# Counting larger rivals to choose two experts, and a router product in four column groups

## The chip, the cores and the metric

The kernel runs on one core of a Trainium2 chip. The metric is device time in microseconds, the median of several runs. A core has TensorE for matrix products, VectorE and ScalarE for elementwise work, GpSimd for a few elementwise operations and for transfers by index, and SyncE (SP), which issues the other transfers. In the rows, PE is TensorE, PEld its loads of the stationary operand, DVE is VectorE, ACT is ScalarE and POOL is GpSimd; a q behind a name (POOLq, SPq) is the engine's instruction queue. The engines run side by side and are ordered by semaphores.

## What is computed

Two layers, each with four sequence mixers (block attention, a state-space mixer, an mLSTM and a latent attention) and a mixture of experts, over 512 tokens of width 1024. The change touches the expert routing most:

```python
def hier_moe(x, w_group, b_group, w_router, b_router, w_gate, w_up, w_down):
    t = x.reshape(bsz * s, d)
    g_prob = jax.nn.softmax((t @ w_group).astype(F32) + b_group.astype(F32), axis=-1)
    g_w, g_idx = lax.top_k(g_prob, 1)
    e_logits = ((t @ w_router).astype(F32) + b_router.astype(F32)).reshape(n_tok, N_EXPERT_GROUPS, EXPERTS_PER_GROUP)
    idx = jnp.broadcast_to(g_idx[:, :, None], (n_tok, 1, EXPERTS_PER_GROUP))
    e_logits = jnp.take_along_axis(e_logits, idx, axis=1)[:, 0]
    e_w, e_idx = lax.top_k(jax.nn.softmax(e_logits, axis=-1), TOP_K_IN_GROUP)
    e_w = e_w / jnp.sum(e_w, axis=-1, keepdims=True)
    expert_id = g_idx * EXPERTS_PER_GROUP + e_idx
    ...
```

So each token picks the best of four groups by the first 4 of 20 router logits, and the two best of that group's four experts by the other 16. Ties go to the lower number.

## The kernel before

After a short setup, each of two layers runs `mixers` and `moe`; `final_norm` closes.

`mixers` follows a list written out by hand in `schedule()`. Each engine walks the list and issues its own part of each step, so the list sets the order within every engine's queue. Step `proj` is a projection of 128 columns with weights split into a high and a low part (three products for each of 8 slices of 128 rows): ScalarE writes the high part (`hi`), GpSimd the low part (line 1108), TensorE multiplies (the matmul helper is line 431), ScalarE copies the result out (`raw`), and for ten of the projections VectorE does a causal convolution (lines 897 and 900) and ScalarE a SiLU (`silu`). ScalarE's part of `proj` also makes the weights of two projections ahead, so whatever ScalarE waits for in between holds them back. `gates_b` is a chain of VectorE scans for the gate rows (lines 917 to 933); `gates_c` is one Exp on ScalarE over four rows that this chain ends with (`rows2`, line 761), and `gate_cols` a transpose of the other rows. `ssd_a`, `ssd_b` and `ml_a`, `ml_b` are the state-space and mLSTM heads; `decays` (lines 780 and 782) are ScalarE exponentials in them. `projT` of `mv0` and `mv1` are the mLSTM value projections.

`moe` first routes all tokens, then loops over 16 experts. In `route_and_experts` TensorE transposes the normalised tokens (line 1284) into eight banks, ScalarE and VectorE copy four banks each into `h2T`, and TensorE multiplies the router's weights `w_rt`, 20 columns in eight slices of 128 rows, into 20 partitions of one bank (line 1290; the matmul helper of this block is line 1280). ScalarE copies that out (`logitsT`, line 1377) and TensorE transposes it back in four pieces (line 1294). VectorE adds the bias (line 1437), finds the first maximum of the groups (`first_max`, five dependent operations), selects the group's four logits in seven operations (lines 1460 to 1465), finds the first and second maximum in the same way, and writes `chosen` (eight products, line 1474) and their sum `either` (line 1477). TensorE turns `either` into running counts (`places`), VectorE into each token's row in its expert (`place`, lines 1481 and 1483). For each expert VectorE compares `place` with a ramp (`match`, line 1490), TensorE turns the matches into token numbers, VectorE writes them (`idx`, line 1498), and GpSimd gathers 128 tokens by index from the copy `h2` in device memory (line 1271, tile `xe`). Three gathers go ahead of the loop. Then TensorE transposes the gathered tokens (line 1320) and runs gate and up products (`gu_hi`, `gu_lo`), VectorE multiplies the gate (line 1572), and the down product follows.

SP issues the router's weights, the store of `h2` (2 MB) and the weights of two experts (3 MB each), then waits for the first gather (`xe_in[0]`) and the router product before it loads two more. ScalarE makes the high part of the expert weights (line 1383), VectorE the low part (line 1511). After the loop each engine reads a count and branches (lines 1181 and 1182; an expert with more than 128 tokens would run another pass), meets the others at a barrier (line 1191), and `combine` gathers the results by index (line 1696), which waits for nothing but its place in GpSimd's queue.

Of the kernel before, what the change touches and what calls it, by code (L numbers as in the profile page):

```python
# [24 lines left out]
P = 128  # L25
D = 1024
# [130 lines left out]
def build(nc, A, known):  # L157
# [3 lines left out]
    with top:  # L161
# [10 lines left out]
        order_bf = sb(top, "order_bf", [P, 2, P], BF16)  # L172
        cos_t = sb(top, "cos_t", [P, T])
# [15 lines left out]
        setup(nc, A, known, seen, C, const, ident_bf, neg_bf, ccols, token_bf, order_bf, pick, cos_t, sin_t, rows1, rows2, x_tm, h_tm, ms, eps)  # L189
        for layer in range(L):  # L190
            NAMED[0] = f"_{layer}"
            mixers(nc, A, known, seen, layer, bank, C, ident_bf, neg_bf, pick, cos_t, sin_t, rows1, rows2, par, pcol,
                   arena, x_tm, h_tm, ms, eps)
            moe(nc, A, known, seen, layer, bank, C, ccols, token_bf, order_bf, par, pcol, x_tm, h_tm, ms, eps)
# [40 lines left out]
def setup(nc, A, known, seen, C, const, ident_bf, neg_bf, ccols, token_bf, order_bf, pick, cos_t, sin_t, rows1, rows2, x_tm, h_tm, ms, eps):  # L235

    with ExitStack() as ctx:
# [7 lines left out]
        with nc.Block() as block:  # L245
# [16 lines left out]
            def _(dve):  # L262
# [877 lines left out]
def moe(nc, A, known, seen, layer, bank, C, ccols, token_bf, order_bf, par, pcol, x_tm, h_tm, ms, eps):  # L1140

    with ExitStack() as ctx:
# [16 lines left out]
        w_rt = sb("w_rt", [P, KD, NR])  # L1159
        logitsT = ye[:, 0, 0:T]  # L1160
        lg = sb("lg", [P, NT, NR])
        sm = sb("sm", [P, 24, NT])
        oh_g = sb("oh_g", [P, NT, NG])
        oh_e = sb("oh_e", [P, 2, NT, EG])
        el = sb("el", [P, NT, EG])
# [25 lines left out]
        nc.all_engine_barrier()  # L1191
# [3 lines left out]
def route_and_experts(nc, A, known, seen, layer, bank, C, ccols, token_bf, order_bf, par, pcol, B):  # L1195
    h_tm, h2T, w_gu, w_down, w_hi, w_lo, xe, xT_hi, xT_lo = (B[n] for n in ("h_tm", "h2T", "w_gu", "w_down", "w_hi", "w_lo", "xe", "xT_hi", "xT_lo"))
    act_g, hid, hidT, ye = (B[n] for n in ("act_g", "hid", "hidT", "ye"))
    w_rt, lg, sm, oh_g, oh_e, el, tmp4, tmp16, chosen, place = (B[n] for n in ("w_rt", "lg", "sm", "oh_g", "oh_e", "el", "tmp4", "tmp16", "chosen", "place"))
    match, idx1, rows_of, counts, weight = (B[n] for n in ("match", "idx1", "rows_of", "counts", "weight"))
    cf, logitsT, either = B["cf"], B["logitsT"], B["either"]  # L1200
# [9 lines left out]
    with ExitStack() as ctx:  # L1210
# [8 lines left out]
        with nc.allow_low_precision(reason="counts below 2 ** 24 are exact in float32 and as integers"), nc.Block() as block:  # L1219
# [57 lines left out]
            def _(pe):  # L1277
# [94 lines left out]
            def _(act):  # L1372
# [4 lines left out]
                act.activation(logitsT[0:NR, :], bank[0][0:NR, :], ACT.Copy).then_inc(scalar.done, scalar.step("logitsT"))  # L1377
# [52 lines left out]
            def _(dve):  # L1430
                tt, ts, stt = dve.tensor_tensor, dve.tensor_scalar, dve.scalar_tensor_tensor
                for k in range(1, KD, 2):
                    dve.wait_ge(tensor.done, tensor.at(f"hT{k}"))
                    dve.tensor_copy(h2T[:, k, :], bank[k][:, :]).then_inc(vector.done, vector.step(f"hT{k}"))
                dve.wait_ge(tensor.done, tensor.at("logits"))
                bias = par[:, PARAMS["router_b"][0]:PARAMS["router_b"][0] + NR].rearrange("p (o n) -> p o n", o=1).to_broadcast([P, NT, NR])
                tt(lg[:, :, :], bank[1][:, 0:NT * NR].rearrange("p (i n) -> p i n", i=NT), bias, ALU.add).then_inc(vector.done, vector.step())
                dve.wait_ge(vector.done, vector.n)

                def first_max(values, best, onehot):  # L1440

                    dve.tensor_reduce(best, values, AX.X, ALU.max).then_inc(vector.done, vector.step())
                    dve.wait_ge(vector.done, vector.n)
                    tt(onehot, values, each(best, EG), ALU.is_equal).then_inc(vector.done, vector.step())
                    dve.wait_ge(vector.done, vector.n)
                    tt(onehot, onehot, rank, ALU.mult).then_inc(vector.done, vector.step())
                    dve.wait_ge(vector.done, vector.n)
                    dve.tensor_reduce(S_(1), onehot, AX.X, ALU.max).then_inc(vector.done, vector.step())
                    dve.wait_ge(vector.done, vector.n)
                    tt(onehot, onehot, each(S_(1), EG), ALU.is_equal).then_inc(vector.done, vector.step())  # L1450
                    dve.wait_ge(vector.done, vector.n)

                first_max(lg[:, :, 0:NG], S_(0), oh_g[:, :, :])
                tt(tmp4[:, :, :], lg[:, :, 0:NG], each(S_(0), NG), ALU.subtract).then_inc(vector.done, vector.step("group_less_max"))

                for g_ in range(NG):
                    lg_g = lg[:, :, NG + g_ * EG:NG + (g_ + 1) * EG]
                    one = oh_g[:, :, g_:g_ + 1].to_broadcast([P, NT, EG])
                    if g_ == 0:
# [384 lines left out]
```

## Time and profile before

| | us |
|---|---|
| median of 3 runs (1164.36 to 1165.24) | 1165.08 |
| the profiled execution | 1165.01 |
| its span in the trace | 1163.3 |
| TensorE busy in it | 990.1 (85%) |
| VectorE busy | 647.5 (56%) |
| ScalarE busy | 518.5 (45%) |
| GpSimd busy | 248.8 (21%) |

The trace is of one execution. Times in its rows count from the start of the span. The rows further down give the start of an instruction or a run of equal ones, its length, engine, source line, operation, output and inputs, count, and in brackets the idle time before it and what ended that.

### The profile page before, as it was taken

What the parts mean: (1) busy time and instruction counts of PE and PEld (TensorE: products, weight loads), DVE (VectorE), ACT (ScalarE), POOL (GpSimd) and SP (SyncE); (2) the same over time, 40 slices, a digit from 0 to 9 for tenths busy, and PEclk for the clock granted to TensorE, in tenths of its full rate; (3) what the DMA queues carried; (4) which work ended last, traced back from release to release, by engine and by line L of the source; (5) the groups of instructions that cost most, each with busy time, mean ns of one, the idle gap of its engine ahead of it and who ended that gap; (6) DMA issues with size and microseconds to landing.
All of it is one profiled execution on the core that took longest, in us unless ns stands there. A gap on an engine that the chain in (4) does not pass through costs nothing. (4 is left out here: it accounts for less than half of the span.)

```text
span 1163.3 us, 12020 instructions
## 1 busy us (share of the span) xinstructions
PE 990.1 (85%) x4264; PEld 683.3 (59%) x4265; DVE 647.5 (56%) x955; ACT 518.5 (45%) x886; POOL 248.8 (21%) x188
## 2 busy tenths in 40 slices
PE   2999999997895699999189999999979849999960
PEld 2787676554463566666077867665546526777630
DVE  5795245535313577776459824545451246777736
ACT  5536433636103365664264463354441126555622
POOL 1454223106000211110244331430410010111002
PEclk9999999999997699999689999999989869999985
DMA  5437111102107889994562720220030288999925
GB/s 191 173 101 262 40 55 70 72 1 76 52 1 280 330 314 412 416 417 182 181 223 77 248 109 19 73 89 21 1 127 0 77 331 325 410 407 412 369 74 217
DMA packets 50782, 210.42 MB, mean 181 GB/s; under 512 B 4256, under 2 KB 18848, under 8 KB 34336
## 3 DMA queue, kind: packets, MB, share of 16 engines
q1 hardware_dynamic: 43808, 184.45, 41.2%
q0 software_dynamic: 6912, 25.17, 5.9%
q8 instruction: 36, 0.59, 0.2%
q14 instruction: 26, 0.21, 0.1%
HBM read 171.85 MB, written 37.75 MB: 180 GB/s over the span
## 5 line engine op out<-in xcount | busy, mean ns | idle before, releaser
L1511 DVE TENSOR_TENSOR gu_lo<-w_gu,gu_hi 128x2048 fp32r<-128x2048 f32 x64 | 146.5, 2291 | 89.0 <-ACT gu_hi L1383 89.0
L1108 POOL TENSOR_TENSOR w_lo<-ring,w_hi 128x512 fp32r<-128x512 f32 x104 | 140.0, 1357 | 240.3 <-ACT w_hi L684 240.3
L431 PE MATMUL bank<-hT_hi,w_hi 128*128 128x512 f32 x416 | 171.1, 411 | 10.1 <-ACT conv L684 5.5
L431 PE MATMUL bank<-hT_hi,w_lo 128*128 128x512 f32 x416 | 162.7, 391 | 0.0
L431 PE MATMUL bank<-hT_lo,w_hi 128*128 128x512 f32 x416 | 162.6, 391 | 0.0
L1383 ACT ACTIVATE gu_hi<-w_gu 128x2048 fp32r<-128x2048 f32 x64 | 122.3, 1913 | 76.8 <-PE bank L1280 76.8
L1280 PE MATMUL bank<-w_down,hidT 128*128 128x512 f32 x256 | 115.4, 593 | 1.5 <-ACT hidT L1408 1.5
L1280 PE MATMUL bank<-gu_hi,xT_hi 128*128 128x512 f32 x256 | 105.8, 413 | 6.4 <-DVE xT_lo L1516 6.4
L1271 POOL DMA_INDIRECT xe<-h,idx x32 | 41.8, 1306 | 298.2 <-DVE ye L1578 214.6
L1280 PE MATMUL bank<-gu_lo,xT_hi 128*128 128x512 f32 x256 | 102.6, 401 | 0.0
L1280 PE MATMUL bank<-gu_hi,xT_lo 128*128 128x512 f32 x256 | 102.4, 400 | 0.0
L431 PEld LDWEIGHTS bank<-hT_hi,w_hi 128*128 128x128 f32 x416 | 78.5, 189 | 33.2 <-issue 8.0
L431 PEld LDWEIGHTS bank<-hT_lo,w_hi 128*128 128x128 f32 x416 | 78.5, 189 | 18.3 <-issue 3.3
L431 PEld LDWEIGHTS bank<-hT_hi,w_lo 128*128 128x128 f32 x416 | 78.4, 188 | 16.8
L431 PE MATMUL bank<-arena 128*64 128x512 f32 (+3 forms) x192 | 66.3, 487 | 13.7 <-DVE arena L1055 10.3
L219 ACT ACTIVATE arena<-arena 128x1024 f32<-128x1024 f32 x20 | 21.1, 1055 | 124.8 <-DVE arena L1086 89.1
L684 ACT ACTIVATE w_hi<-ring 128x512 fp32r<-128x512 f32 x104 | 63.7, 626 | 26.3 <-PE bank L431 23.2
L1280 PEld LDWEIGHTS bank<-w_down,hidT 128*128 128x128 f32 x256 | 46.3, 190 | 48.0 <-issue 45.9
L900 DVE SCALAR_TENSOR_TENSOR conv<-raw,par,conv 128x512 f32<-128x512 f32 x60 | 67.5, 1125 | 2.1
L1280 PEld LDWEIGHTS bank<-gu_hi,xT_hi 128*128 128x128 f32 x256 | 49.8, 195 | 17.7 <-DVE xT_lo L1516 8.2
L684 ACT ACTIVATE arena<-bank 128x256 f32<-128x256 f32 (+2 forms) x60 | 30.2, 510 | 64.1 <-PE bank L583 52.6
L431 PEld LDWEIGHTS bank<-arena 128*64 128x64 f32 (+1 forms) x192 | 28.1, 166 | 50.2 <-issue 44.1
(245 smaller groups left out, 1649.6 us busy)
## 6 DMA issues: line engine op xcount, KB each, us to landing
w_gu<-in_w_moe SPq DMA_DIRECT2D x64, 1024.0 KB, 11.5
w_down<-in_w_moe SPq DMA_DIRECT2D x32, 1024.0 KB, 8.0
ring<-in_w_in SPq DMA_DIRECT2D x24, 1024.0 KB, 4.9
y<-ye SPq DMA_DIRECT2D x32, 512.0 KB, 7.0
y<-zeros SPq DMA_DIRECT2D x2, 5120.0 KB, 20.6
residual<-arena SPq DMA_DIRECT2D x2, 2048.0 KB, 12.0
ring<-in_w_out SPq DMA_DIRECT2D x4, 1024.0 KB, 4.9
arena<-residual SPq DMA_DIRECT2D x2, 2048.0 KB, 7.9
```

What stands on the lines that cost most here:

```text
L219: act.activation(scratch, x, ACT.Square, accum_out=ms[:, i:i + 1]).then_inc(scalar.done, scalar.step())
L431: return pe.matmul(out, lhsT, rhs, start=start, stop=stop, skip_group_check=True)
L684: act.activation(out, src, func, **kw).then_inc(scalar.done, scalar.step(name))
L900: ins = dve.scalar_tensor_tensor(cv[name], src(j), pcol("conv_w", 4 * n + j), cv[name], ALU.mult, ALU.add)
L1108: pool.tensor_tensor(w_lo[:, n % 2, HALF[part], :], ring[:, slot % 2, HALF[part], at:at + P], w_hi[:, n % 2, HALF[part], :].bitcast(F32), ...
L1271: pool.indirect_dma_start(xe[:, at, :], None, A["h2"], bass.IndirectOffsetOnAxis(ap=idx1[:, at:at + 1], axis=0)).then_inc(xe_in[at], 16)
L1280: return pe.matmul(out, lhsT, rhs, start=start, stop=stop, skip_group_check=True)
L1383: act.activation(w_hi[:, part, :], w_gu[:, e % GU_AHEAD, part, :], ACT.Copy).then_inc(scalar.done, scalar.step(f"w_hi{part}{e}"))
L1511: tt(w_lo[:, part, :], w_gu[:, e % GU_AHEAD, part, :], w_hi[:, part, :].bitcast(F32), ALU.subtract).then_inc(vector.done, vector.step(f"w_ ...
```

## The change

Seven parts:

- Router product: the weights are padded to 32 columns, and slice k goes to column group k mod 4, that is, to partitions 32 g to 32 g + 31 of the same bank; each group sums two slices. ScalarE copies all 128 partitions.
- In place of the four transposes, four products with `fold` (128 x 20, four unit matrices under each other) transpose and add the four groups. `fold` is built in the setup by three VectorE operations.
- VectorE adds the biases in two operations, and then compares, for all four groups at once, each logit with each of its three rivals and itself: `above` (larger) and `equal` times `earlier` (a tie with an earlier one). The sum over the rivals is the expert's `order`; 0 is first, 1 is second. The group's maximum is found in between. `either` is order < 2 within the chosen group; `chosen[c]` is order = c, written while TensorE counts.
- `place` is compared one higher in the first three `match` steps (`match_first`), and the subtraction of one comes after the third index.
- The difference of the two logits for the weights is taken after the third index too.
- `gates_c` moves in the list from before the first `silu` to before `gate_cols`.
- The barrier of line 1191 is gone.

```diff
-    s += [("proj", "small"), ("gates_a", None), ("proj", "x0"), ("gates_b", None), ("proj", "x1"), ("gates_c", None)]
+    s += [("proj", "small"), ("gates_a", None), ("proj", "x0"), ("gates_b", None), ("proj", "x1")]
     s += [("silu", "x0"), ("proj", "B0"), ("silu", "x1"),
-          ("proj", "B1"), ("silu", "B0"), ("proj", "C0"), ("silu", "B1"), ("gate_cols", None), ("proj", "C1"),
+          ("proj", "B1"), ("silu", "B0"), ("proj", "C0"), ("silu", "B1"), ("gates_c", None), ("gate_cols", None), ("proj", "C1"),
...
+                dve.tensor_tensor(fold[:, :], C["ident"][:, 0:NR], C["ident"][:, 32:32 + NR], ALU.add).then_inc(vector.done, vector.step())
+                for at in (64, 96):
+                    dve.wait_ge(vector.done, vector.n)
+                    dve.tensor_tensor(fold[:, :], fold[:, :], C["ident"][:, at:at + NR], ALU.add).then_inc(vector.done, vector.step())
...
-        nc.all_engine_barrier()
         combine(nc, A, known, seen, rows_of, weight, xe, ye, w_gu, x_tm, h_tm, ms, eps)
...
-                    engine = (scalar, vector)[k % 2]
+                    engine, group = (scalar, vector)[k % 2], k % 4
                     pe.wait_ge(engine.done, engine.at(f"hT{k}"))
-                    m = mm(bank[0][0:NR, :], w_rt[:, k, :], h2T[:, k, :], k == 0, k == KD - 1)
+                    m = mm(bank[0][32 * group:32 * group + 32, :], w_rt[:, k, :], h2T[:, k, :], k < 4, k >= 4)
...
-                    m = pe.transpose(bank[1][:, i * NR:(i + 1) * NR], logitsT[0:NR, i * P:(i + 1) * P], C["ident"][0:NR, 0:NR])
+                    m = mm(bank[1][:, i * NR:(i + 1) * NR], logitsT[:, i * P:(i + 1) * P], fold[:, :], True, True)
...
-                act.activation(logitsT[0:NR, :], bank[0][0:NR, :], ACT.Copy).then_inc(scalar.done, scalar.step("logitsT"))
+                act.activation(logitsT, bank[0][:, :], ACT.Copy).then_inc(scalar.done, scalar.step("logitsT"))
...
-                first_max(lg[:, :, 0:NG], S_(0), oh_g[:, :, :])
...
+                tt(lg_x.rearrange("p (i g) e -> p i (g e)", i=NT), logits[:, :, NG:NR], bias[:, :, NG:NR].to_broadcast([P, NT, NE]), ALU.add).then_inc(vector.done, vector.step("lg_x"))
+                tt(lg_g[:, :, :], logits[:, :, 0:NG], bias[:, :, 0:NG].to_broadcast([P, NT, NG]), ALU.add).then_inc(vector.done, vector.step("lg_g"))
+                other = lg_x.rearrange("p r (o f) -> p r o f", o=1).to_broadcast([P, NT * NG, EG, EG])
+                mine = lg_x.rearrange("p r (e o) -> p r e o", o=1).to_broadcast([P, NT * NG, EG, EG])
+                tt(above[:, :, :, :], other, mine, ALU.is_gt).then_inc(vector.done, vector.step("above"))
+                dve.tensor_reduce(S_(0), lg_g[:, :, :], AX.X, ALU.max).then_inc(vector.done, vector.step("group_max"))
+                tt(equal[:, :, :, :], other, mine, ALU.is_equal).then_inc(vector.done, vector.step("equal"))
+                tt(oh_g[:, :, :], lg_g[:, :, :], each(S_(0), NG), ALU.is_equal).then_inc(vector.done, vector.step("group_best"))
+                tt(equal[:, :, :, :], equal[:, :, :, :], earlier.rearrange("p (o e) f -> p o e f", o=1).to_broadcast([P, NT * NG, EG, EG]), ALU.mult)\
+                    .then_inc(vector.done, vector.step("equal_earlier"))
+                tt(oh_g[:, :, :], oh_g[:, :, :], rank, ALU.mult).then_inc(vector.done, vector.step("group_rank"))
+                tt(above[:, :, :, :], above[:, :, :, :], equal[:, :, :, :], ALU.add).then_inc(vector.done, vector.step("ahead"))
+                dve.tensor_reduce(S_(1), oh_g[:, :, :], AX.X, ALU.max).then_inc(vector.done, vector.step("group_first"))
+                dve.tensor_reduce(order[:, :, :], above[:, :, :, :], AX.X, ALU.add).then_inc(vector.done, vector.step("order"))
+                tt(oh_g[:, :, :], oh_g[:, :, :], each(S_(1), NG), ALU.is_equal).then_inc(vector.done, vector.step("group"))
+                in_group = oh_g.rearrange("p i (g o) -> p (i g) o", o=1).to_broadcast([P, NT * NG, EG])
+                per_row = lambda v: v.rearrange("p i (g e) -> p (i g) e", g=NG)
+                stt(per_row(either), order[:, :, :], 2.0, in_group, ALU.is_lt, ALU.mult).then_inc(vector.done, vector.step("chosen"))
+                tt(tmp4[:, :, :], lg_g[:, :, :], each(S_(0), NG), ALU.subtract).then_inc(vector.done, vector.step("group_less_max"))
                 for c in range(2):
+                    stt(per_row(chosen[:, c, :, :]), order[:, :, :], float(c), in_group, ALU.is_equal, ALU.mult).then_inc(vector.done, vector.step(f"chosen{c}"))
                 pos = places[:, 0:NT * NE].rearrange("p (i e) -> p i e", i=NT)
+                from_one = tmp16
+                stt(from_one[:, :, :], pos, 1.0, either[:, :, :], ALU.add, ALU.mult).then_inc(vector.done, vector.step("from_one"))
+                def match_first(e):
+                    iota = C["iota"].rearrange("p (o s) -> p o s", o=1).to_broadcast([P, NT, P])
+                    stt(match[:, e % 2, :, :], iota, 1.0, from_one[:, :, e:e + 1].to_broadcast([P, NT, P]), ALU.add, ALU.is_equal).then_inc(vector.done, vector.step(f"match{e}"))
...
-                match_tokens(0)
-                match_tokens(1)
+                match_first(0)
+                match_first(1)
                 index(0)
-                match_tokens(2)
+                match_first(2)
                 index(1)
                 index(2)
+                ts(place[:, :, :], from_one[:, :, :], -1.0, None, ALU.add).then_inc(vector.done, vector.step("place"))
+                for c in range(2):
+                    tt(from_one[:, :, :], chosen[:, c, :, :], lg_x.rearrange("p (i g) e -> p i (g e)", i=NT), ALU.mult).then_inc(vector.done, vector.step())
+                    dve.tensor_reduce(S_(2 + c), from_one[:, :, :], AX.X, ALU.add).then_inc(vector.done, vector.step())
+                tt(S_(4), S_(3), S_(2), ALU.subtract).then_inc(vector.done, vector.step("second_less_first"))
```

The comparison tensors have 16 x 4 x 4 = 256 elements in each partition, in bfloat16; the waits between dependent operations are left out here.

## Rows read from the trace of the kernel before

**Rows 1.** Stretch, length; busy PE, PEld, DVE, ACT, POOL; clock, DMA share, GB/s.
```profile
371.00:376.00 5.00, 0.15 (x3) 0.05 (x1) 4.05 (x24) 4.78 (x4) 0.00 (x0) 0.66 1.00 423
```
**Rows 2.** Timeline of layer 0's routing: start, length, engine, line, operation, count.
```profile
363.01 7.04 PE L1280 MATMUL bank<-w_gu,w_rt 128*20 128x512 f32 x16
...
370.73 0.42 PE L1294 MATMUL bank<-const,ye 20*128 20x20 f32 x4 [0.68 <-ACT ye L1377]
371.19 0.24 DVE L1437 TENSOR_TENSOR lg<-bank,par 128x80 f32<-128x80 f32 x1 [7.38 <-PE bank L1294]
...
377.21 0.23 DVE L1477 TENSOR_TENSOR either<-chosen 128x64 bf16<-128x64 f32 x1
...
378.15 0.22 DVE L1481 SCALAR_TENSOR_TENSOR place<-bank,either 128x64 f32<-128x64 f32 x1 [0.72 <-PE bank L1280]
378.41 0.20 DVE L1483 TENSOR_SCALAR place<-place 128x64 f32<-128x64 f32 x1
378.64 1.29 DVE L1490 TENSOR_TENSOR match<-const,place 128x512 bf16<-128x512 f32 x2
...
380.87 1.11 POOL L1271 DMA_INDIRECT xe<-h,idx  x1 [24.25 <-DVE idx L1498]
...
381.34 4.48 DVE L1511 TENSOR_TENSOR gu_lo<-w_gu,gu_hi 128x2048 fp32r<-128x2048 f32 x2
...
385.15 1.97 PE L1320 MATMUL bank<-const,xe 128*128 128x128 f32 x8 [4.09 <-DMA xe<-h,idx]
...
398.18 0.42 DVE L1572 TENSOR_TENSOR hid<-bank,act_g 128x256 f32<-128x256 f32 x1
```
**Rows 3.** Timeline: a product of two heads in two column groups (`ssd_b`), layer 0.
```profile
113.47 2.38 PE L431 MATMUL bank<-tri,xdt 128*64 128x512 f32 x16 [0.49 <-DVE tri L973]
```
**Rows 4.** Busy time by one-microsecond stretches, end of the weight stream, both layers.
```profile
378.00:379.00 1.00, 0.03 (x2) 0.00 (x0) 0.78 (x3) 0.00 (x0) 0.00 (x0) 0.50 0.81 336
379.00:380.00 1.00, 0.27 (x4) 0.19 (x4) 1.00 (x4) 0.00 (x0) 0.00 (x0) 0.50 0.02 8
...
945.00:946.00 1.00, 0.00 (x0) 0.00 (x0) 0.93 (x4) 0.00 (x0) 0.00 (x0) 0.50 0.64 262
```
**Rows 5.** Transfers issued near 357, 381, 385, 401-406, 411-416; last: landing, us.
```profile
h<-arena SPq DMA_DIRECT2D x1, 2048.0 KB, 7.7
...
xe<-h,idx POOLq DMA_INDIRECT x1, 4.2
...
xe<-h,idx POOLq DMA_INDIRECT x1, 11.6
...
xe<-h,idx POOLq DMA_INDIRECT x1, 6.1
...
xe<-h,idx POOLq DMA_INDIRECT x1, 11.7
```
**Rows 6.** Timeline of layer 1's routing: the first transposes of gathered tokens.
```profile
951.69 1.97 PE L1320 MATMUL bank<-const,xe 128*128 128x128 f32 x8 [3.99 <-DMA xe<-h,idx]
```
**Rows 7.** Timeline and one stretch, mixers, layer 0; last row layer 1.
```profile
52.28 0.63 ACT L684 ACTIVATE rows<-rows 4x512 f32<-4x512 f32 x1 [6.53 <-DVE rows L932]
...
56.91 0.47 PE L431 MATMUL bank<-hT_hi,w_hi 128*128 128x512 f32 x1 [2.74 <-ACT conv L684]
...
65.00:75.00 10.00, 10.00 (x50) 8.36 (x49) 9.68 (x11) 4.05 (x8) 6.12 (x4) 1.00 0.26 90
...
91.69 2.96 POOL L1108 TENSOR_TENSOR w_lo<-ring,w_hi 128x512 fp32r<-128x512 f32 x2 [1.82 <-ACT w_hi L684]
...
98.97 1.28 ACT L780 ACT_TABLE_LOAD   x1 [3.11 <-DVE diag L966]
...
672.37 0.79 ACT L684 ACTIVATE v_aug<-bank 128x128 f32<-128x128 f32 x4 [0.81 <-PE bank L431]
```
**Rows 8.** Queue instructions of line 1191: length, then first and last start.
```profile
L1191 POOLq EVENT_SEMAPHORE  x4: 17/17/17, 563.3 to 1129.9; - x4
L1191 POOLq COMPARE_BRANCH  x2: 45/45/45, 562.6 to 1129.0; - x2
```

More of the change, by code:

```diff
@@ L172, in build @@
         order_bf = sb(top, "order_bf", [P, 2, P], BF16)
+        fold = sb(top, "fold", [P, NR])
         cos_t = sb(top, "cos_t", [P, T])
@@ L187, in pcol @@
             return par[:, PARAMS[name][0] + i:PARAMS[name][0] + i + 1]
-        setup(nc, A, known, seen, C, const, ident_bf, neg_bf, ccols, token_bf, order_bf, pick, cos_t, sin_t, rows1, rows2, x_tm, h_tm, ms, eps)
+        setup(nc, A, known, seen, fold, C, const, ident_bf, neg_bf, ccols, token_bf, order_bf, pick, cos_t, sin_t, rows1, rows2, x_tm, h_tm, ms, eps)
         for layer in range(L):
@@ L193, in build @@
                    arena, x_tm, h_tm, ms, eps)
-            moe(nc, A, known, seen, layer, bank, C, ccols, token_bf, order_bf, par, pcol, x_tm, h_tm, ms, eps)
+            moe(nc, A, known, seen, layer, bank, fold, C, ccols, token_bf, order_bf, par, pcol, x_tm, h_tm, ms, eps)
         NAMED[0] = ""
@@ L232, in normalise, with setup @@
         dve.scalar_tensor_tensor(out, x, ms[:, 2 * NT + i:2 * NT + i + 1], gain, ALU.mult, ALU.mult).then_inc(vector.done, vector.step(f"h{i}"))
-def setup(nc, A, known, seen, C, const, ident_bf, neg_bf, ccols, token_bf, order_bf, pick, cos_t, sin_t, rows1, rows2, x_tm, h_tm, ms, eps):
+def setup(nc, A, known, seen, fold, C, const, ident_bf, neg_bf, ccols, token_bf, order_bf, pick, cos_t, sin_t, rows1, rows2, x_tm, h_tm, ms, eps):
     with ExitStack() as ctx:
@@ L1137, in mixers, with moe @@
         record(seen, steps)
-def moe(nc, A, known, seen, layer, bank, C, ccols, token_bf, order_bf, par, pcol, x_tm, h_tm, ms, eps):
+def moe(nc, A, known, seen, layer, bank, fold, C, ccols, token_bf, order_bf, par, pcol, x_tm, h_tm, ms, eps):
     with ExitStack() as ctx:
@@ L1158, in moe @@
         ye = sb("ye", [P, 2, D])
-        w_rt = sb("w_rt", [P, KD, NR])
+        w_rt = sb("w_rt", [P, KD, 32])
         logitsT = ye[:, 0, 0:T]
-        lg = sb("lg", [P, NT, NR])
+        lg_g = sb("lg_g", [P, NT, NG])
+        lg_x = sb("lg_x", [P, NT * NG, EG])
+        order = sb("order", [P, NT * NG, EG])
+        pairs = ye[:, 1, 0:256].bitcast(BF16)
+        above, equal = (pairs[:, n * 256:(n + 1) * 256].rearrange("p (r e f) -> p r e f", e=EG, f=EG) for n in range(2))
+        earlier = ye[:, 1, 256:264].bitcast(BF16).rearrange("p (e f) -> p e f", f=EG)
         sm = sb("sm", [P, 24, NT])
         oh_g = sb("oh_g", [P, NT, NG])
-        oh_e = sb("oh_e", [P, 2, NT, EG])
-        el = sb("el", [P, NT, EG])
         tmp4 = sb("tmp4", [P, NT, NG])
@@ L1197, in route_and_experts @@
     act_g, hid, hidT, ye = (B[n] for n in ("act_g", "hid", "hidT", "ye"))
-    w_rt, lg, sm, oh_g, oh_e, el, tmp4, tmp16, chosen, place = (B[n] for n in ("w_rt", "lg", "sm", "oh_g", "oh_e", "el", "tmp4", "tmp16", "chosen", "place"))
+    w_rt, lg_g, lg_x, order, above, equal, earlier = (B[n] for n in ("w_rt", "lg_g", "lg_x", "order", "above", "equal", "earlier"))
+    sm, oh_g, tmp4, tmp16, chosen, place = (B[n] for n in ("sm", "oh_g", "tmp4", "tmp16", "chosen", "place"))
     match, idx1, rows_of, counts, weight = (B[n] for n in ("match", "idx1", "rows_of", "counts", "weight"))
-    cf, logitsT, either = B["cf"], B["logitsT"], B["either"]
+    cf, logitsT, either, fold = B["cf"], B["logitsT"], B["either"], B["fold"]
     rank = ccols[:, COLS["rank"][0]:COLS["rank"][0] + EG].rearrange("p (o e) -> p o e", o=1).to_broadcast([P, NT, EG])
@@ L1437, in _ @@
[L1437 to L1451, printed above, removed]
@@ L1476, in _ @@
-                dve.wait_ge(vector.done, vector.n)
-                tt(either[:, :, :], chosen[:, 0, :, :], chosen[:, 1, :, :], ALU.add).then_inc(vector.done, vector.step("chosen"))
+                logits = bank[1][:, 0:NT * NR].rearrange("p (i n) -> p i n", i=NT)
+                bias = par[:, PARAMS["router_b"][0]:PARAMS["router_b"][0] + NR].rearrange("p (o n) -> p o n", o=1)
+                tt(lg_x.rearrange("p (i g) e -> p i (g e)", i=NT), logits[:, :, NG:NR], bias[:, :, NG:NR].to_broadcast([P, NT, NE]), ALU.add).then_inc(vector.done, vector.step("lg_x"))
```

46 lines of the change are left out of this document (20 added, 26 removed).

## The prediction, made before the result was known

> **What bounds the kernel now.** The page's chain of waits covers only the last 12 us, so I read the engine lines (TensorE busy 990.1 of 1163.3 us, 85%) and looked for places where TensorE stands still. The table of five-microsecond stretches shows the largest: in the routing of each layer TensorE works 0.15 of 5 us, its granted clock falls to 0.66, and the DMA engines are full (share 1.00) [rows 1]. The timeline of that stretch [rows 2] is one serial chain: router product on TensorE (363.01, 7.04 us, 16 passes), four small transposes (370.73), the bias sum on VectorE (371.19), some 30 dependent VectorE operations up to `either` (377.21), the places on TensorE, `place` in two steps (378.15, 378.41), the first comparison (378.64), the first token gather on GpSimd (380.87), and TensorE's first transposes of gathered tokens (385.15), after 4.09 us of waiting for that gather. Layer 1 repeats it, with its transposes at 951.69 [rows 6]. Behind the gather TensorE is the bound of the expert loop, so what the chain gains up to the landing of the first gather moves the rest of the layer.
>
> **Router product.** Before, 16 passes of 512 columns follow each other: 7.04 / 16 = 0.44 us each. After, the eight 128-row products go to four groups of 32 output partitions. The trace has two groups side by side: the SSD product alternates heads on partitions 0 to 63 and 64 to 127; its 16 passes cover 2 x 2 x (512 + 384 + 256 + 128) = 5120 columns, 4.4 us at the router's rate, and take 2.38 us [rows 3]: 1.85 times faster. No row shows four. Fully side by side, the passes form four rounds, 1.8 us; in pairs 3.6; not at all 7.04. I take four, with 0.2 for the last bank copies: 2.0 us, 5.0 saved. ScalarE's copy of the product keeps its 512 columns. The fold replaces four single-pass transposes, 0.42 us, by four two-pass products with 128 stationary columns: between 0 and +0.42; I take +0.4, twice the passes.
>
> **VectorE chain.** Before: from 371.19 to 377.21 + 0.23 = 377.44, 6.25 us. After, the longest path is lg_x (0.24), above, equal, equal_earlier, ahead, order, then the group's last comparison and `either`. The five middle ones have 256 elements; the row of that size takes 0.42, 2.1 together. The two last take at most 0.23 each, and seven gaps of 0.04 (378.15 + 0.22 to 378.41) make 0.3: 3.1 us, 3.15 saved. The bf16 operations could be quicker (nothing here bounds that better than a third off two of them, 0.3), and broadcast patterns slower (0.3). The group's operations sit between the long ones. One step of `place` leaves the path: 378.64 - 378.41 = 0.23 saved. `match_first` does the same 512 elements. Behind the third index come six short operations more, at most 6 x 0.27 = 1.6 us, ahead of ScalarE's second Exp and of the two low parts of the weights (381.34, 4.48 us): they end at 385.82 - 8.0 + 1.6 = 379.4, while VectorE's next step follows the landing by TensorE's transposes (1.97 us at 385.15) and a ScalarE copy, so this costs nothing unless the gather lands before 377. The first gather is so issued 5.0 - 0.4 + 3.15 + 0.23 = 8.0 us earlier: 372.9.
>
> **What is late next: the weight stream.** GpSimd also waits for the stored h2; it lands 7.7 us after an issue that precedes 363.01, so before 370.7 [rows 5]: no hold. But SP has put 8 MB on the queue (h2, two experts), and that stream ends at 378.8 (share 0.81 in 378 to 379, 0.02 after) [rows 4]. Before, the gather began behind it and landed in 4.2 us. After, it begins six microseconds inside it. Gathers inside weight traffic take 6.1 (where the traffic ended meanwhile) to 11.7 us [rows 5]. I take the crowded pace, 11.6, until the stream ends: 5.9 of 11.6 is 51% of the way; the rest at the lone pace is 0.49 x 4.2 = 2.1 us, so it lands at 380.9. That is 4.25 us earlier than 385.15. In layer 1 the stream ends at 945.6 [rows 4]; with the same 2.1 it lands at 947.7, 4.0 earlier than 951.69 [rows 6]. Bounds: nothing moved before 378.8, then the 3.1 us of the lone 4.2 that remain after descriptor generation (1.1): 381.9, 3.2 saved; the best crowded row, 6.1: 379.0, 6.15 saved; undisturbed, 8.0. So of 8.0 us about half is given back. SP's next loads wait for this landing as before and shift with it; the second and third gather then run ahead of them.
> The Trainium skill ("DMA: Bandwidth & Descriptors", Queues, rings and completion order) says that each DMA engine takes turns between queue rows, a packet at a time. By that the gather would get a fair turn and the sum would be that of rival (a); the rows at 11.6 and 11.7 speak against it.
>
> **Third gate rows (`gates_c`).** Before, ScalarE waits 6.53 us for VectorE's scans until 52.28, and TensorE then waits 2.74 us at 56.91 for weights that ScalarE prepares [rows 7]. Moved behind silu B1, this stall goes. But from 65 to 75 VectorE is busy 9.68 of 10 (its stretches to 95 look alike), ScalarE 4.05: the convolutions set the pace, and silu by silu ScalarE hands out the weight parts. The next place where TensorE meets that chain is the mLSTM value projection, which needs the low parts that GpSimd makes from 91.69 to 94.65, after the last convolutions' silu; then ScalarE's decays start at 98.97, released by VectorE. So layer 0 gains 0 to 0.4 us. In layer 1 ScalarE waited 0.81 us for TensorE at 672.37; that can go: 0.7. The moved Exp adds a table switch there and back (1.28 each [rows 7], one more than before) and lies in ScalarE's idle share of 65 to 75; uncovered it would cost 2.6 a layer. Sum -0.8, bounds -5.5 (both stalls pass through) to +5.1.
>
> **Barrier and setup.** In layer 0 GpSimd reaches the branch at 562.6 and the removed barrier lets it go at 563.3; the next gathers hang on GpSimd alone [rows 8]. 0.6 a layer, 1.2 in all; bounds 0 and 1.8 (the last rows differ by 0.9). The three setup operations on `fold` run while VectorE waits for the sines; at most 0.6 if not hidden. The wider router weights are one load of 128 KB in place of 80.
>
> **Sum**, against the profiled execution (1165.01 us, span 1163.3, so 1.7 around it; the median 1165.08 is the same): -4.25 - 4.0 - 0.8 - 1.2 = -10.3, 1154.7 us.
>
> **The rivals.**
> (a) Fair turns on the DMA engines: the gather lands in 6.1 us, 6.15 saved a layer: -12.3 - 2.0 = -14.3, 1150.7. For it: the row at 6.1; against: the rows at 11.6 and 11.7. Chance 0.17; the forecast has 0.57.
> (b) The change doesn't do what it says, four groups do not run side by side: the gather is issued 3.0 us earlier, at 377.9, almost at the stream's end, and lands near 382.2: 2.9 a layer, -5.8 - 2.0 = -7.8, 1157.2. Two groups do overlap in the trace. 0.08.
> (c) The `gates_c` stall passes through to the end: 2 x 2.74 instead of 0.8: -9.45 - 5.5 = -14.9, 1150.1. Against it VectorE's 9.68 of 10. 0.07.
> (d) Its table switches stop the convolution chain for their whole 2.6 us in each layer: -9.45 + 5.1 = -4.3, 1160.7. 0.06.
> (e) Slower: the three first gathers now start crowded and stay behind each other, each served in 11.6 us. An expert takes (562.6 - 385.15) / 16 = 11.1 us, the tail included; it decides from where service is longer than that. Thirteen later gathers lose 0.5 each: +6.5 less 4.1 a layer, +4.8 - 2.0: +2.8, 1167.8. Against it: the stream pauses at 379, where the backlog can clear. 0.05.
>
> **How the numbers follow.** The likeliest is 1154.7. Its own bounds (3.2 to 6.15 a layer, barrier 0 to 1.8, the gate rows a microsecond either way) give 1150 to 1160. Taking in (a), (b) and (c) and leaving most of (d) and (e): 1149 to 1160. A measurement of this kernel can tell about 0.2%, 2.3 us, from no change. All cases but (e) are faster by more: 0.92 with some off for what I have not seen; same 0.04, slower 0.04.
>
> **What the changed profile would show.** The router's 16 passes inside about 2 us, and the sum `lg_x` near 366.5; `either` 3.1 us after it; the first gather issued near 373 but taking about 8 us, landing close behind the end of the weight stream at 379; the rest of the expert loop shifted unchanged. No TensorE wait near 54, one instead of about 2 us ahead of the value projection near 91, VectorE just as busy. I am wrong if the gather lands well before 379, if the expert loop doesn't shift with it, or if stages behind 113 us move by more than a microsecond.

## The result and the profile after

The changed kernel takes 1154.57 us (median of 6 runs, 1153.04 to 1158.3) against 1164.72 for the kernel before (6 runs); the ratio is 0.9913, 95% interval 0.9897 to 0.9928. The forecast was 1154.7. The profiled execution took 1156.33 us, its span is 1154.5, so it is 1.8 us slower than the median, and it is 8.8 us shorter than the span of before where the medians are 10.2 apart. One execution among those behind the ratios of the experiments (5570 us, of the changed kernel run again) is in the slow state and left out.

The timeline of layer 0's routing, which answers to [rows 2]:

```profile
357.76 5.12 PE L1292 MATMUL bank<-const,arena 128*128 128x128 f32 x32 [5.15 <-PEq L205]
...
362.81 1.92 PE L1288 MATMUL bank<-w_gu,w_rt 128*32 128x512 f32 x16
...
365.45 1.07 PE L1288 MATMUL bank<-fold,ye 128*128 128x20 f32 x8 [0.72 <-ACT ye L1385]
366.55 0.23 DVE L1449 TENSOR_TENSOR lg_x<-bank,par 128x64 f32<-128x64 f32 x1 [2.87 <-PE bank L1288]
...
366.81 0.43 DVE L1455 TENSOR_TENSOR ye<-lg_x 128x256 bf16<-128x256 f32 x1
...
367.69 0.29 DVE L1462 TENSOR_TENSOR ye<-ye 128x256 bf16<-128x256 bf16 x1
...
368.34 0.42 DVE L1471 TENSOR_REDUCE order<-ye 128x64 f32<-128x256 bf16 x1
...
368.87 0.23 DVE L1477 SCALAR_TENSOR_TENSOR either<-order,oh_g 128x64 bf16<-128x64 f32 x1
...
370.07 1.29 DVE L1493 SCALAR_TENSOR_TENSOR match<-const,tmp 128x512 bf16<-128x512 f32 x2
...
372.31 1.11 POOL L1279 DMA_INDIRECT xe<-h,idx  x1 [14.47 <-DVE idx L1508]
...
381.24 1.97 PE L1328 MATMUL bank<-const,xe 128*128 128x128 f32 x8 [8.74 <-DMA xe<-h,idx]
```

The product of 16 passes takes 1.92 us and `either` ends at 369.10. The gather is issued 8.56 us earlier, and TensorE then waits 8.74 us for it where it had waited 4.09: of 8.56 us, 3.91 arrive at the gathered tokens. The same stretch as [rows 1], and the first expert's products (stretch, length; busy PE, PEld, DVE, ACT, POOL; clock, DMA share, GB/s):

```profile
371.00:376.00 5.00, 0.57 (x12) 0.38 (x8) 4.40 (x14) 3.45 (x4) 3.08 (x3) 0.50 1.00 423
...
385.00:388.00 3.00, 2.78 (x7) 2.20 (x8) 0.76 (x2) 0.00 (x0) 0.00 (x0) 0.50 1.00 412
388.00:391.00 3.00, 3.00 (x9) 2.32 (x8) 0.00 (x0) 0.26 (x1) 0.00 (x0) 0.50 1.01 421
391.00:394.00 3.00, 3.00 (x15) 2.45 (x14) 1.31 (x1) 2.97 (x3) 0.00 (x0) 0.93 1.02 426
```

The DMA engines no longer pause anywhere between the router and the second expert, and the first gate and up products start at the half clock (9 passes start in 3 us; 15 at nearly the full one). Layer 1, beside [rows 6]:

```profile
934.80 0.98 POOL L1279 DMA_INDIRECT xe<-h,idx  x1 [14.95 <-DVE idx L1508]
...
943.44 1.97 PE L1328 MATMUL bank<-const,xe 128*128 128x128 f32 x8 [8.35 <-DMA xe<-h,idx]
```

The mixers, beside [rows 7] and [rows 3]: the wait near 57 us is gone, one of 2.44 us stands ahead of the value projection, and in this execution TensorE works at nearly the half clock behind it.

```profile
53.64 0.39 PE L436 MATMUL bank<-hT_hi,w_hi 128*128 128x512 f32 x1
...
93.69 0.35 PE L436 MATMUL bank<-w_hi,hT_hi 128*128 128x256 f32 x1 [2.44 <-POOL w_lo L1113]
```

```profile
94.50:98.00 3.50, 3.50 (x19) 3.50 (x18) 3.36 (x5) 0.63 (x1) 0.73 (x1) 0.52 1.09 388
```

The profiled execution is one of several traces. Lengths of the stages, worked out from the starts of the same instructions in each: the kernel before, the experiment that moves the gate rows alone, and three executions of the changed kernel (the two last from the experiments below).

| stage, us | before | gate rows alone | changed | again | third |
|---|---|---|---|---|---|
| layer 0: mixers, to the router's load | 337.1 | 338.7 | 338.3 | 339.0 | 339.1 |
| transposes ahead of the router | 6.51 | 5.62 | 5.10 | 5.21 | 5.19 |
| router to the first gather's issue | 17.86 | 17.86 | 9.50 | 9.49 | 9.50 |
| issue to the first gathered tokens | 4.28 | 4.35 | 8.93 | 8.92 | 9.01 |
| experts, to the last copy | 172.6 | 170.9 | 172.4 | 170.9 | 170.8 |
| last copy to the combine's first gather | 6.40 | 6.41 | 5.73 | 5.73 | 5.72 |
| combine, to layer 1 | 21.1 | 21.4 | 21.7 | 20.7 | 20.8 |
| layer 1: mixers | 337.9 | 340.0 | 338.7 | 338.8 | 341.3 |
| transposes | 6.49 | 5.66 | 5.67 | 5.19 | 5.61 |
| router to issue | 17.77 | 17.77 | 9.40 | 9.40 | 9.40 |
| issue to tokens | 4.28 | 4.21 | 8.64 | 8.90 | 8.89 |
| experts | 172.6 | 171.0 | 172.5 | 171.0 | 171.1 |
| last copy to combine | 6.41 | 6.41 | 5.83 | 5.84 | 5.83 |
| rest | 32.6 | 32.6 | 32.7 | 33.1 | 32.9 |

Three rows are the change: the chain from the router to the gather (8.36 us less in each layer, the same in every execution), the gather itself (4.3 before, 8.4 to 9.0 in the six traces with this chain and this stream, 8.74 on average), and the way to the combine (0.67 and 0.58 less). Together -2 x (8.36 - 4.46) - 1.25 = -9.05 us. The other rows vary between executions of one program: in the three of the changed kernel the mixers of a layer by up to 2.6 us, the experts by 1.6, the transposes by 0.5. The one profiled execution of before lies at the edge of the table there: its transposes are the slowest, its mixers the fastest.

### The profile page after: what moved, and what is told of

Read it like the earlier page. It is cut to its first block and busy times, and to the rows that moved or that the text cites. A ratio compares the mean times of both kernels' runs of the same rounds, so it can differ in the third digit from the quotient of the medians.

```text
span 1154.5 us, 11995 instructions
## 1 busy us (share of the span) xinstructions
PE 977.6 (85%) x4272; PEld 677.7 (59%) x4273; DVE 645.5 (56%) x932; ACT 521.7 (45%) x888; POOL 246.3 (21%) x188
## 5 line engine op out<-in xcount | busy, mean ns | idle before, releaser
L436 PE MATMUL bank<-hT_hi,w_hi 128*128 128x512 f32 x416 | 170.9, 411 | 6.8 <-issue 2.3
L436 PE MATMUL bank<-arena 128*64 128x512 f32 (+3 forms) x192 | 67.4, 495 | 13.6 <-DVE arena L1060 10.2
L220 ACT ACTIVATE arena<-arena 128x1024 f32<-128x1024 f32 x20 | 21.1, 1055 | 125.0 <-DVE arena L1091 89.9
L689 ACT ACTIVATE w_hi<-ring 128x512 fp32r<-128x512 f32 x104 | 63.7, 626 | 20.6 <-PE bank L436 18.0
## 6 DMA issues: line engine op xcount, KB each, us to landing
y<-zeros SPq DMA_DIRECT2D x2, 5120.0 KB, 20.7
```

The lines of the kernel that those rows point to most:

```text
L220: act.activation(scratch, x, ACT.Square, accum_out=ms[:, i:i + 1]).then_inc(scalar.done, scalar.step())
L436: return pe.matmul(out, lhsT, rhs, start=start, stop=stop, skip_group_check=True)
L689: act.activation(out, src, func, **kw).then_inc(scalar.done, scalar.step(name))
```

## The experiments

Ratios below are to the kernel before, run beside each on the same chip. The changed kernel gave 0.9914 (0.9893 to 0.9935) and 0.9900 (0.9886 to 0.9915) when it was run again beside the experiments.

> The changed kernel once more, beside the three that follow, so that differences of a microsecond or two can be read against it on the same chip. Expected: 0.991 of the kernel before, about 1154.6 us. Its second trace also shows which of the shifts in the mixers come back: if TensorE's wait of 2.44 us ahead of the value projection near 93.7 us comes back, it belongs to the order of the list; if the half clock behind it (94.5 to 97.9 us) comes back too, the wait and not chance brings it.

It came back at 0.9914. The wait of 2.40 us at 93.91 is there again; the half clock behind it is not:

```profile
93.91 0.35 PE L436 MATMUL bank<-w_hi,hT_hi 128*128 128x256 f32 x1 [2.40 <-POOL w_lo L1113]
```

```profile
94.50:98.00 3.50, 3.50 (x30) 3.36 (x29) 3.39 (x4) 0.63 (x1) 0.96 (x1) 1.00 1.08 385
```

So the wait belongs to the order of the list, the slow stretch to the single execution. 30 passes fit where 19 did, at a granted clock of 1.00 in place of 0.52.

### The third gate rows

```diff
-... ("gates_b", None), ("proj", "x1"), ("gates_c", None)]
+... ("gates_b", None), ("proj", "x1")]
-... ("silu", "B1"), ("gate_cols", None), ...
+... ("silu", "B1"), ("gates_c", None), ("gate_cols", None), ...
```

> The kernel before with nothing but gates_c moved. By the prediction: -0.8 us, 0.9993 of the kernel before, about 1163.9. By the theory read from the changed kernel's trace: the wait of 2.74 us near 57 us comes back as a wait of about 2.4 us ahead of the value projection, so nothing is gained by the wait itself, and behind it TensorE works some 3.4 us at the half clock, which costs about 1.2 us in layer 0 and up to as much in layer 1: +1 to +2.4, about 1.0015, 1166.5.

Measured 1.0006 (0.9993 to 1.0019): between -0.8 and +2.2 us. The wait is again only displaced, and no slow stretch follows:

```profile
93.75 0.35 PE L431 MATMUL bank<-w_hi,hT_hi 128*128 128x256 f32 x1 [2.41 <-POOL w_lo L1108]
```

The same two lines the other way round, in the changed kernel:

> The changed kernel with gates_c at its old place. By the prediction this loses 0.8 us: 0.992 of the kernel before, 1155.4. By the theory that the move costs time through the clock, it gains 1 to 2.4 us: 0.9895, about 1152.8, with TensorE waiting 2.7 us near 54 us again and not ahead of the value projection.

Measured 0.9916 (0.9898 to 0.9934), the same as the changed kernel's 0.9914. Its trace has the old wait back (2.74 us, at 56.44) and none ahead of the value projection. The two runs agree that the move is worth nothing that can be measured here. That falls on both sides: the gain of 0.8 is not shown, and the theory of a loss through the clock, which I had read from one trace, is not either.

### The barrier

```diff
+        nc.all_engine_barrier()
         combine(nc, A, known, seen, ...)
```

> The changed kernel with the barrier ahead of the combine put back. By the prediction it costs 0.6 us a layer: +1.2, about 1155.8. By the changed kernel's trace, where layer 0 issues the combine's gathers 0.66 us earlier against the last store but VectorE then waits 0.94 us for the third gather and has nothing of it left, it costs 0.6 in layer 1 alone: +0.6, about 1155.2.

> The barrier put back once more, since the first time it cost 0.4% with an uncertainty of 0.26% where the prediction's price is 0.1%. In its trace the barrier stands for 0.8 us between the last store's end and the combine's first gather in layer 0. Expected by the prediction: +1.2 us against the changed kernel beside it; if the first comparison was right, +4.7 again.

Measured 0.9954 (0.9939 to 0.9970) and 0.9918 (0.9899 to 0.9938), that is 0.40% and 0.18% above the changed kernel beside them: +4.7 and +2.1 us, each uncertain by about 3. The traces are sharper. From the last copy of expert outputs to the combine's first gather, in the changed kernel and then with the barrier back:

```profile
553.62 0.69 DVE L1596 COPY ye<-bank 128x512 f32<-128x512 f32 x1 [3.97 <-PE bank L1288]
...
559.35 0.94 POOL L1714 DMA_INDIRECT xe<-y,rows_of  x1 [36.82 <-PEq L1708]
```

```profile
553.92 0.69 DVE L1597 COPY ye<-bank 128x512 f32<-128x512 f32 x1 [3.97 <-PE bank L1289]
560.45 0.94 POOL L1715 DMA_INDIRECT xe<-y,rows_of  x1 [37.65 <-PEq L1709]
```

5.73 us against 6.53: 0.8 in layer 0; in layer 1, 5.83 and 6.41, 0.6. Both traces with the barrier back agree on this to 0.02. So the barrier costs 0.6 to 0.8 us a layer on this path, where 0.6 was forecast; the 4.7 of the first comparison is more than any row shows and did not come back. The combine that follows varies by as much (20.7 to 21.7 us in the table); VectorE stands 9.4 us of it waiting for one gather.

### The column groups and the weight stream

Four kernels make a table: four column groups or one, the second expert's loads early or late. One column group (the copy and the fold use 32 partitions then):

```diff
-                    m = mm(bank[0][32 * group:32 * group + 32, :], w_rt[:, k, :], h2T[:, k, :], k < 4, k >= 4)
+                    m = mm(bank[0][0:32, :], w_rt[:, k, :], h2T[:, k, :], k == 0, k == KD - 1)
```

> The changed kernel with the router product in one column group, as before (32 columns, 16 passes after each other): the gather is issued 5.1 us later, near 377.4 us. If the stream did not matter, this would cost 5.1 us a layer: 1164.8. With the stream: by the prediction the gather lands at 382.2 in place of 380.9, +1.3 a layer, 1157.2; by turns between the queues, its transfer falls into the last 2 us of the stream and it lands near 382.5 to 383, +1.3 to 1.8 a layer, 1157.2 to 1158.2.

Measured 0.9966 (0.9948 to 0.9983), 1160.1 us: by the ratios 6 to 7.7 us more than the changed kernel, uncertain by some 3.

```profile
363.60 7.05 PE L1288 MATMUL bank<-w_gu,w_rt 128*32 128x512 f32 x16
...
378.17 1.11 POOL L1279 DMA_INDIRECT xe<-h,idx  x1 [19.62 <-DVE idx L1508]
...
384.01 1.97 PE L1328 MATMUL bank<-const,xe 128*128 128x128 f32 x8 [5.66 <-DMA xe<-h,idx]
```

The product takes 7.05 us in place of 1.92, and the gather is issued 5.1 us later, counted from the router's first pass; but the tokens come 5.84 us after the issue (6.36 in layer 1), not 8.9. Late loads:

```diff
-                for e in range(2):
-                    load_gu(e, 0)
-                    load_gu(e, 1)
-                    load_down(e)
+                load_gu(0, 0)
+                load_gu(0, 1)
+                load_down(0)
                 sp.wait_ge(xe_in[0], 16)
                 sp.wait_ge(tensor.done, tensor.at("logitsT"))
+                load_gu(1, 0)
+                load_gu(1, 1)
+                load_down(1)
                 load_gu(2, 0)
```

> The changed kernel, but SP issues the second expert's three loads (3 MB) only when the first gather has landed, ahead of the loads that wait there anyway. It measures what the weight stream costs the gather. The first expert's loads then end near 373.4 us, a microsecond after the gather's issue, so the gather should land 4.2 to 4.8 us after its issue, as it did alone, and not 8.9. By the theory that the stream is what holds the gather: 4.1 to 4.6 us a layer, in all -8.2 to -9.2, about 1145.9 us, 0.984 of the kernel before. By the rival that the loads are missed later (the second expert's gate and up weights would land at about 380 to 386 us, against a first use near 386): the gain comes back as waits of ScalarE for weights in the second and third expert, and the time stays within 1152 to 1156.

Measured 0.9872 (0.9845 to 0.9899), 1149.2 us. The gather is back at the pace of one alone:

```profile
373.55 1.12 POOL L1281 DMA_INDIRECT xe<-h,idx  x1 [15.02 <-DVE idx L1510]
...
378.11 1.97 PE L1330 MATMUL bank<-const,xe 128*128 128x128 f32 x8 [4.37 <-DMA xe<-h,idx]
```

> Both of the last two edits. With the second expert's loads out of the way, the gather's time should follow its issue one to one, so that the single column group costs its whole 5.1 us a layer against the kernel with late loads alone: +10.2, about 1156. If it costs no more here than with the early loads (about 3 us in all), something else than the stream hides the router product's time.

Measured 0.9952 (0.9931 to 0.9972), 0.8% or 9.3 us slower than late loads alone, uncertain by 4, where 10.2 was expected. At the end, 9.3 cannot be told from the 6 to 7.7 that one group costs behind the stream; the rows at the tokens are what tells the cases apart. The four cases, from the router's first pass to the first gathered tokens (to the issue, and from there), layer 0 and 1:

| | second expert early | late |
|---|---|---|
| four groups | 9.50 + 8.93, 9.40 + 8.64 | 9.49 + 4.56, 9.40 + 4.65 |
| one group | 14.57 + 5.84, 14.49 + 6.36 | 14.58 + 4.36, 14.46 + 4.26 |

The groups always save 5.1 us up to the issue. With the stream, 2.4 of them are left at the tokens (sums 18.2 and 20.6); without it 4.8 (14.06 and 18.83). The stream costs the gather 4.2 us with four groups and 1.8 with one: it is the stream that hides part of the router product's time, and taking the stream away shows it.

> The changed kernel with late loads for the second expert and gates_c at its old place: the version that should be the fastest if both theories hold. Late loads -8.7, gates_c back -1 to -2.4 against the changed kernel: about 1144, 0.982 of the kernel before. If the move of gates_c is worth 0.8 as predicted, it is slower than late loads alone by that: 1146.7.

Measured 0.9855 (0.9822 to 0.9888), 1148.7 us: no difference from late loads alone that the intervals show, as for the gate rows elsewhere. Both are faster than either kernel by their medians, and their intervals lie below that of the kernel before; those of late loads (up to 0.9899) still overlap the changed kernel's (from 0.9893 and 0.9886). Of the 8.4 us that late loads bring at the tokens only 3 to 7 arrive at the end by the ratios; in these traces the expert loop is 1.2 us a layer longer (172.6 us on average of four, against 171.5 of six in the changed kernel), with a stretch at half clock in the second expert's products:

```profile
393.00:397.00 4.00, 4.00 (x11) 3.14 (x12) 2.96 (x3) 0.90 (x2) 0.23 (x1) 0.57 1.01 428
```

### What the clock takes

```diff
+                def warm(n):
+                    for i in range(n):
+                        pe.transpose(bank[4][:, 0:P], h_tm[:, i % NT, 0:P], C["ident"])
...
                 m.then_inc(tensor.done, tensor.step("logits"))
+                warm(14)
...
                 m.then_inc(tensor.done, tensor.step("places"))
+                warm(6)
...
+                warm(50)
                 turn(0)
+                warm(12)
```

> The changed kernel with idle products added: transposes of 128x128 whose output nobody reads fill TensorE's waits in the routing (14 behind the logits, 6 behind the places, 50 ahead of the first gathered tokens, 12 ahead of the first gate and up products; one takes 0.16 us at the full clock, 0.23 at the half). It prices the clock. In the changed kernel the first gate and up products run at the half clock from 385.2 to 391.3 us: 14 passes 0.43 us apart in place of 0.23, 2.8 us, and about 8 passes, 1.7 us, in layer 1. If what TensorE does before decides the clock, and that time is on the path, this gives 4.5 us: 1150, 0.987 of the kernel before. If the clock falls all the same, the 50 products take 11.5 us in a wait of 8.7 and it is slower by some 3 us a layer: 1160.

Measured 0.9888 (0.9872 to 0.9904), beside 0.9900 (0.9886 to 0.9915) for the changed kernel: 1.4 us, which these intervals do not separate from nothing. In layer 0 the trace shows that the clock did follow:

```profile
373.15 8.56 PE L1292 MATMUL bank<-const,arena 128*128 128x128 f32 x50
...
385.44 0.50 PE L1288 MATMUL bank<-gu_hi,xT_hi 128*128 128x512 f32 x1 [0.70 <-DVE xT_lo L1542]
385.77 0.40 PE L1288 MATMUL bank<-gu_lo,xT_hi 128*128 128x512 f32 x1
386.01 0.39 PE L1288 MATMUL bank<-gu_hi,xT_lo 128*128 128x512 f32 x1
```

```profile
374.00:376.00 2.00, 2.00 (x12) 2.00 (x11) 1.90 (x7) 0.80 (x3) 1.39 (x3) 0.50 1.01 426
...
386.00:388.00 2.00, 2.00 (x10) 1.67 (x9) 0.00 (x0) 0.00 (x0) 0.00 (x0) 1.00 1.01 422
```

The first gate and up products are 0.23 us apart from the third on, at a granted clock of 1.00, where the changed kernel's are 0.43 apart until 391, at 0.50. The clock fell while the 50 idle products ran, too (0.50 from 374 to 378), and was back at 1.00 before the tokens came; at the half clock they start 0.17 us apart, not the expected 0.23. The expert loop shrank to 168.6 and 169.3 us, 1.5 to 2.2 less than the shortest without the idle products. In layer 1 the tokens came 2 us later after the router's load than in the changed kernel, but not because of the products ahead of them, as TensorE still waited for the gather:

```profile
941.69 1.40 PE L1334 MATMUL bank<-const,xe 128*128 128x128 f32 x8 [2.44 <-DMA xe<-h,idx]
```

The gather took 9.91 us there (9.23 in layer 0), and the transposes ahead of the router 6.54 in place of 5.67; why the gather was longer is open. That in layer 0 the clock was at its full level behind a TensorE kept busy, and at half behind one that waited, is shown; that the 4.5 us can be had is not.

> Late loads for the second expert together with the idle products (26 of them ahead of the first gathered tokens, as the wait there is 4.4 us). With late loads alone TensorE ran at the half clock from 382.1 to 386.2 and again from 393.0 to 396.5 us in layer 0, about 9 and 8 passes by 0.2 us, 3.4 us, and about 2 in layer 1; this is why only part of the 4.3 us a layer arrived. If the clock is what took it, this version comes to about 1144, 0.982 of the kernel before; if not, it stays at 1149.

Measured 0.9868 (0.9851 to 0.9886), 1150.9 us: no better than late loads without the idle products. The clock was there for the first expert (products 0.23 us apart from 381.1), and the next limit came up:

```profile
386.21 1.91 ACT L1401 ACTIVATE gu_hi<-w_gu 128x2048 fp32r<-128x2048 f32 x1 [6.33 <-DMA w_gu<-in_w_moe]
...
390.83 0.69 PE L1370 MATMUL bank<-const,hid 128*128 128x128 f32 x2 [3.35 <-DVE hid L1600]
```

The second expert's weights land as ScalarE waits for them, its copy and VectorE's half of it stand ahead of the first expert's gate, and TensorE waits 3.35 us for `hid`; behind that wait its products are 0.43 us apart again until 396.9. This is the rival that was named for late loads; in this trace it decides once the first expert runs at the full clock.

> The changed kernel beside these three, to compare them on the same chip: 0.991 of the kernel before.

It gave 0.9900 and is the base for the three runs beside it.

## Why the prediction was right, and where it was not

The total is right (1154.57 against 1154.7), but not through each of its terms, and that it fits to 0.1 us is luck: the rows that repeat in every trace add up to -9.05 us, not -10.3, and the largest term came near its size by another mechanism than the one it was worked out from.

- **Router product: right.** 1.92 us against 2.0; with one group 7.05, so all four groups run side by side. The fold costs 0.65 more than the transposes (1.07 against 0.42), not 0.4.
- **VectorE chain: right in its path, too long by half a microsecond.** From `lg_x` at 366.55 to the end of `either` at 369.10 it is 2.55 us, not 3.1: the two operations with bf16 on both sides took 0.29 in place of 0.42, and the pieces of the group's chain between the long ones filled the gaps. `lg_x` stood at 366.55 (forecast 366.5), the gather's issue at 372.31 (372.9). From the router's first pass to the issue 8.36 us are saved; 8.0 were forecast. The low parts ended at 378.6 and hid the six late operations.
- **The gather in the stream: nearly right in size, wrong in mechanism.** Forecast: 8.0 us from issue to landing, at a slow pace from the first moment until the stream ends at 378.8, landing just behind that end. Measured: 8.74 on average, and it landed at 381.2 while the stream still ran: the second expert's last load landed at 383.0. The end of the stream had been taken as fixed, though three gathers of 512 KB now share the engines with it. The DMA view of two stretches (queue; packets, MB, share of the engines) shows two phases:

```profile
q1 hardware_dynamic: 231, 1.63, 101.6%
...
q1 hardware_dynamic: 112, 0.79, 63.0%
q0 software_dynamic: 112, 0.46, 37.7%
```

  From 372.4 to 376.2 (first row) no packet of the gather's queue q0 moves, though its issue began at 372.31. From 377 to 380 (the other rows) both queues move 112 packets, which is what turns of one packet each would give. The rule that I had weighed and set aside, on the Trainium skill's page "DMA: Bandwidth & Descriptors" (Queues, rings and completion order), describes this second phase, and the trace agrees with it as far as these equal numbers go. Rival (a) had the mechanism of that phase and failed in its price: the turns begin some 4 us after the issue, where alone the first packet moves some 1.7 after it (before, nothing moves from 381.0 to 382.3 behind an issue at 380.87), so that landing takes 8.74 and not 6.1. Why the start is later in a full stream was not tried and is open. The term itself: 3.9 us a layer, forecast 4.25 and 4.0.

  The kernel before shows both phases already. For its gather issued at 414.15, one of those near 11.7 us [rows 5], the DMA view has nothing of q0 from 414.2 to 419 (first row) and equal numbers from 420 to 423 (the other rows):

```profile
q1 hardware_dynamic: 321, 1.84, 99.3%
...
q1 hardware_dynamic: 98, 0.78, 65.6%
q0 software_dynamic: 94, 0.39, 34.4%
```

  The other row, 11.6, belongs to a gather issued at 384.73, when the one before it was still on its way (issued at 382.29, landed 5.8 us later). So the two rows that were held against turns do not speak against them: they hold a late start or a place behind another gather, and no slow pace all the way.
- **Third gate rows: the displaced wait was right, its value in time was not.** The wait went from 57 to 93.7 as described (2.44 us where 2 was forecast), so the stall did not pass through. The term of -0.8 rested on 0.7 in layer 1, where ScalarE's wait at 672.37 was to go. It did not become time: with the move, `ssd_b` of layer 1 starts 94.6 to 96.9 us after the layer's start in eleven traces (95.5 on average), without it at 94.9 to 95.3 in three. Alone, the move gave between -0.8 and +2.2. Nothing here shows a gain; zero would have been the better term.
- **Barrier: right.** 0.67 and 0.58 us less from copy to gather, forecast 0.6 each.
- **"The expert loop shifted unchanged", "stages behind 113 us move by less than a microsecond": not as stated.** In the profiled execution `ssd_b`, at 113 us, starts 1.28 later, so one of the prediction's signs of being wrong came up, and the first expert runs 6.1 us at the half clock (385.2 to 391.3) where it ran 3.6 (389.1 to 392.7). The table shows such shifts between executions of one program, so they are not put down to the change; the test was too fine for one trace.
- **Rival (b)** priced the loss of the column groups at 2.5 us in all. It was 4.8 at the tokens and 6 to 7.7 at the end: a gather issued near the end of the stream still takes 5.8 to 6.4 us, not the 4.2 of one alone. Much of that is again the late start: issued at 378.17, nothing of it moves from 378.2 to 380.5, while q1 moves the rest of the stream (136 packets), where a gather alone begins some 1.7 us after its issue. The groups' own saving was right; what the stream hides of it was overrated.

By the rows that repeat in every trace the sum is -9.05 us in place of -10.3: the gather gave back 0.45 us more in all than the chain gained beyond its forecast, and the 0.8 of the gate rows did not come. The medians are 10.2 apart, the interval spans 8.4 to 12.0, so both sums lie in it; the last microsecond is not settled between the change and shifts like those of the transposes (6.5 us in the profiled execution of before, 5.1 to 5.7 in three of the changed kernel).

## What to carry to other kernels

When a chain gets shorter, look at what its last step will now run beside: here the gather moved into the tail of the weight stream and gave back half of the gain, and moving three loads behind it brought back 4 us a layer at the landing. Remove the cover and price the same edit again: at the tokens the column groups were worth 2.4 us a layer behind the stream and 4.8 without it. Ask of a row that is long in a crowd where its time went: here a row of 11.7 us was a late start and then even turns, and reading it as one slow pace gave nearly the right size for the wrong reason. A wait on one engine can move along the list without gain, as the third gate rows did, and one trace is not enough to put a microsecond down to it.

## What was not expected of the hardware

TensorE's clock drops in stretches that differ between executions of the same program. In the same two stretches of layer 1's mixers, two executions of the changed kernel, the one with a span of 1151.9 first, the one with 1154.5 second:

```profile
750.00:754.00 4.00, 4.00 (x19) 3.08 (x19) 3.93 (x6) 0.29 (x1) 0.00 (x0) 1.00 0.00 0
801.00:805.00 4.00, 3.69 (x20) 2.94 (x19) 2.32 (x8) 3.10 (x10) 0.00 (x0) 1.00 0.00 0
```

```profile
750.00:754.00 4.00, 4.00 (x12) 2.91 (x13) 3.93 (x6) 0.00 (x0) 0.00 (x0) 0.59 0.00 0
801.00:805.00 4.00, 4.00 (x17) 3.10 (x17) 2.52 (x7) 1.19 (x3) 0.00 (x0) 0.61 0.00 0
```

12 passes stand where 19 did, at a granted clock of 0.59 in place of 1.00. The mixers of layer 1 took 338.8 us in the first execution and 341.3 in the second; how much of that these stretches make was not taken apart. The difference, 2.5 us, is larger than each of the small terms of this change. Over the six runs of the result the time goes with the mean granted clock: the three at 0.942 or 0.943 took 1153.0 to 1154.2 us, the three at 0.934 to 0.937 took 1154.9 to 1158.3.

The other is the gather's late start: in the full weight stream its first packet moves 4.1 to 4.4 us after the issue in all 14 first gathers of the seven traces with four groups and early loads, with one group, near the end of the stream, 2.5 and 2.8, and alone or almost alone 1.7 to 1.8 in 12.
